# RG-LRU steps moved to GpSimd in a two-layer hybrid decoder step

**Trace summary.** One profiled execution on the slowest core, in us unless ns is written; L12 is line 12 of the kernel. 1 busy time (PEld: TensorE's weight loads), 2 busy tenths in 40 slices (PEclk: granted clock), 3 DMA queues, 4 the chain that ended last, 5 costly groups with the idle time before them and its releaser, 6 DMA issues.

```text
span 3456.0 us, 58413 instructions; the slowest of 8 cores (3422.6 to 3456.0 us)
## 1 busy us (share of the span) xinstructions
PE 2866.5 (83%) x17942; PEld 1661.4 (48%) x17960; DVE 1941.1 (56%) x4126; ACT 1624.2 (47%) x3239; POOL 462.4 (13%) x762
## 2 busy tenths in 40 slices
PE   3876899987799987789988779987667898756988
PEld 2443556444455544355544445554335674423666
DVE  3675264577356468536457716556563656565374
ACT  3774153577244467415267614437442545644252
POOL 2121001022000012100012200001220000221000
PEclk9998999999899999899999989999779999877999
DMA  8573568474565643355544266455457564555654
GB/s 153 97 118 80 104 112 161 84 128 77 121 136 92 118 86 64 80 101 98 119 78 77 43 132 127 86 119 97 116 134 150 99 129 91 99 138 144 123 96 95
DMA packets 115230, 371.51 MB, mean 107 GB/s; under 512 B 12048, under 2 KB 59376, under 8 KB 100336
## 3 DMA queue, kind: packets, MB, share of 16 engines
q0 software_dynamic: 51456, 284.88, 46.9%
q1 hardware_dynamic: 63472, 82.90, 7.5%
HBM read 615.33 MB, written 37.25 MB: 189 GB/s over the span
## 4 chain that ended last, share of the span: by engine, by line
PE 60%; DMA 11%; DVE 10%; ACT 8%; issue 8%; POOL 1%; DVEq 0%; ACTq 0%; SPq 0%; POOLq 0%
PE ps L508 36%; PE ps L1843 9%; DMA R<-w_mg 6%; PE ps L1596 4%; PE ps L914 3%; PE ps L1675 3%; DVE R L1232 2%; PE ps L1184 2%; DMA o_gl<-GF 2%; ACT xT L1273 1%; DMA GF<-sg_s 1%; PE ps L699 1%; DVE R L1227 1%; DMA slab<-ada_t 1%; DVE R L1328 1%
## 5 line engine op out<-in xcount | busy, mean ns | idle before, releaser
L508 PE MATMUL ps<-hT,slab 128*128 128x384 bf16 (+4 forms) x8192 | 1366.1, 326 | 156.9 <-ACT xT L1261 27.9
L508 PEld LDWEIGHTS ps<-hT,slab 128*128 128x128 bf16 x8192 | 801.7, 99 | 698.7 <-issue 254.9
L1794 DVE SCALAR_TENSOR_TENSOR GF<-ps,vecs,GF 128x384 f32<-128x384 f32 (+1 forms) x528 | 301.6, 572 | 211.9 <-ACT GF L1762 142.8
L1843 PE MATMUL ps<-U,slab 128*128 128x384 bf16 (+1 forms) x2112 | 337.2, 319 | 1.3 <-DVE GF L1794 0.8
L1621 DVE SCALAR_TENSOR_TENSOR GF<-GF,ps 128x384 f32<-128x384 f32 (+1 forms) x192 | 101.3, 531 | 421.4 <-PE ps L1596 359.7
L1762 ACT ACTIVATE GF<-ps,vecs 128x384 f32<-128x384 f32 (+1 forms) x264 | 171.5, 651 | 315.9 <-PE ps L508 314.1
L1577 ACT ACTIVATE GF<-ps 128x384 f32<-128x384 f32 (+1 forms) x192 | 87.6, 475 | 471.2 <-PE ps L508 410.9
L508 PE MATMUL ps<-hT,R 128*128 128x384 bf16 (+1 forms) x1152 | 201.9, 337 | 101.3 <-DMA R<-w_mg 101.0
L1232 DVE SCALAR_TENSOR_TENSOR R<-ps,vecs,R 128x384 f32<-128x384 f32 (+1 forms) x432 | 247.4, 573 | 47.5 <-DVE R L1236 1.4
L705 ACT ACTIVATE xb<-xT 128x384 bf16<-128x384 f32 (+1 forms) x192 | 96.4, 504 | 363.7 <-DVE xT L1651 301.8
L1843 PEld LDWEIGHTS ps<-U,slab 128*128 128x128 bf16 x2112 | 206.8, 98 | 121.1 <-issue 5.3
(11 more groups left out here) (197 smaller groups left out, 3547.1 us busy)
## 6 DMA issues: line engine op xcount, KB each, us to landing
slab<-w_up POOLq DMA_DIRECT2D x66, 1024.0 KB, 8.8
slab<-w_dn POOLq DMA_DIRECT2D x48, 704.0 KB, 6.9
slab<-w_qv POOLq DMA_DIRECT2D x32, 1024.0 KB, 11.2
slab<-w_ab POOLq DMA_DIRECT2D x48, 640.0 KB, 8.7
slab<-w_xl POOLq DMA_DIRECT2D x24, 992.0 KB, 9.4
slab<-w_gl POOLq DMA_DIRECT2D x24, 992.0 KB, 12.8
R<-w_mg POOLq DMA_DIRECT2D x36, 512.0 KB, 11.2
GF<-sg_s SPq DMA_DIRECT2D x64, 256.0 KB, 3.6
```

What stands on the lines that cost most here:

```text
L508: mm = e.matmul(out[:, :w], lhsT=wv[:, k, col0:col0 + 128], rhs=src[:, k, c0:c0 + w], start=k == 0, stop=k == kc - 1)
L1794: op = e.scalar_tensor_tensor(out=cv[:, :pw], in0=ps[:, j:j + pw], scalar=wj, in1=cv[:, :pw], op0=MUL, op1=ADD)
L1843: mm = e.matmul(ps[:, :w], lhsT=wv[:, k, :], rhs=actT[g][:, k, c0:c0 + w], start=k == 0, stop=k == 21)
```

**Timings so far.**

- time, median of 3: 3559.17 us (3472.0 to 3825.12)
- profiled execution: 3457.5 us
- its span, slowest core: 3456.0 us (others from 3422.6)
- busy in the span: PE / DVE / ACT / POOL: 2866.5 / 1941.1 / 1624.2 / 462.4 us
- busy in the stage 1190 to 1420 us: PE / DVE / ACT / POOL: 186.72 / 169.33 / 163.36 / 47.62 us
- chain that ended last, whole span: PE 60%, DMA 11%, DVE 10%, ACT 8%, issue 8%, POOL 1%

**Reference program.**

```python
def _rg_lru(x, h0, wa, ba, wx, bx, lam, reset_first):
    ...
    r = jax.nn.sigmoid(jnp.einsum('btnc,ncd->btnd', xb, wa.astype(jnp.float32)).reshape(B, T, W) + ba)
    i = jax.nn.sigmoid(jnp.einsum('btnc,ncd->btnd', xb, wx.astype(jnp.float32)).reshape(B, T, W) + bx)
    log_a = -LRU_C * r * jax.nn.softplus(-lam.astype(jnp.float32))   # log(sigmoid(L)^(c r))
    a = jnp.exp(log_a)
    mult = jnp.sqrt(-jnp.expm1(2.0 * log_a))                          # sqrt(1 - a^2)
    if reset_first:  # sequence start at position 0 (Griffin reset)
        mult = mult.at[:, 0].set(1.0)
    A, Bc = lax.associative_scan(_lin_combine, (a, mult * i * x32), axis=1)
    h = A * h0.astype(jnp.float32)[:, None] + Bc
    return h, h[:, -1]
...
    # in the mixer
    xc, new_conv = _causal_conv(xl, conv_buf, p['lru_conv_w'], p['lru_conv_b'])
    hl, h_last = _rg_lru(xc, h0, p['lru_wa'], p['lru_ba'], p['lru_wx'], p['lru_bx'], p['lru_lambda'], reset_first)
    yA = hl.astype(h.dtype) * jax.nn.gelu(gl)
```

**Change tried.** The second exponential on ACT goes; Pool squares the decay instead (M = T*T), and the square root on ACT reads that, with scale and bias of a quarter, so that it yields half the root. Pool forms I*XC and then I*XC + XC, and one DVE product replaces two. The product of state and gelu goes from DVE to Pool except in the eighth unit. Pool's steps stand in its program behind the Sbf steps and ahead of the next unit's cast.

```diff
--- before.py
+++ after.py
@@ -276,6 +276,7 @@
         junk = sb("junk", (128, 256), BF16)
         warm = sb("warm", (128, 64))
         epsc = sb("epsc", (128, 1))
+        quart = sb("quart", (128, 1))
         banks = Banks([ctx.enter_context(nc.psum_tensor("ps%d" % i, [128, 512], F32))[:, :] for i in range(8)])
 
 
@@ -306,6 +307,10 @@
 
         def ntile(g):
             return GROUPS[g][1] + (1 if smp(g) else 0)
+
+        def ya_sig(u):
+
+            return lru_pool if u < 7 else lru_dve
 
         def unit(u):
             return u // 2, u % 2
@@ -465,12 +470,12 @@
                         s0bs.give((l, h, q), gla_pe, l, g, "oS", h, q)
             for u in range(8):
                 for ci in range(3):
-                    XCs.give((l, g, u, ci), lru_dve, l, g, "yA", u, ci)
+                    XCs.give((l, g, u, ci), ya_sig(u), l, g, "yA", u, ci)
                     xbs.give(("xcb", l, g, u, ci), lru_pe, l, g, "i", u, 2)
                     Ts.give((l, g, u, ci), lru_dve, l, g, "scan", u, ci)
                     Ms.give((l, g, u, ci), lru_dve, l, g, "scan", u, ci)
-                    Is.give((l, g, u, ci), lru_dve, l, g, "m1", u, ci)
-                    Gs.give((l, g, u, ci), lru_dve, l, g, "yA", u, ci)
+                    Is.give((l, g, u, ci), lru_dve, l, g, "m2", u, ci)
+                    Gs.give((l, g, u, ci), ya_sig(u), l, g, "yA", u, ci)
                     if BLOCKS[g][u % 2][3]:
                         xps.give((l, g, u, ci), lru_dve, l, g, "conv", u, ci)
             if not smp(g):
@@ -525,6 +530,7 @@
             e.memset(maskS[:], 1.0).then_inc(*konst.up("s0"))
             e.memset(M16[:], 1.0).then_inc(*konst.up("m0"))
             e.memset(Rp[:], 1.0).then_inc(*konst.up("rp0"))
+            e.memset(quart[:], 0.25).then_inc(*konst.up("quart"))
             e.memset(epsc[:], EPS).then_inc(*konst.up("eps"))
             e.wait_ge(*konst.at("eps"))
             e.tensor_copy(out=identb[:], in_=identf).then_inc(*konst.up("ib"))
@@ -1280,10 +1286,7 @@
             e.wait_ge(*lru_act.at(l, g, "tr", u, 2))
             for ci in range(3):
                 c = 3 * g3 + ci
-                T, M = Ts.of(l, g, u, ci), Ms.of(l, g, u, ci)
-                wait_if(e, Ms.before(l, g, u, ci))
-                e.activation(out=M[:, :w], in_=T[:, :w], func=AF.Exp, scale=dr[:, 12 + c:13 + c], bias=dr[:, 12 + c:13 + c]).then_inc(*lru_act.up(l, g, "em", u, ci))
-                e.wait_ge(*lru_act.at(l, g, "em", u, ci))
+                T = Ts.of(l, g, u, ci)
                 e.activation(out=T[:, :w], in_=T[:, :w], func=AF.Exp, scale=dr[:, c:c + 1], bias=dr[:, c:c + 1]).then_inc(*lru_act.up(l, g, "ea", u, ci))
                 if after:
                     after(ci)
@@ -1292,7 +1295,8 @@
             w = BLOCKS[g][u % 2][1]
             for ci in range(3):
                 M = Ms.of(l, g, u, ci)
-                e.activation(out=M[:, :w], in_=M[:, :w], func=AF.Sqrt, scale=-1.0, bias=1.0).then_inc(*lru_act.up(l, g, "sq", u, ci))
+                e.wait_ge(*lru_pool.at(l, g, "mm", u, ci))
+                e.activation(out=M[:, :w], in_=M[:, :w], func=AF.Sqrt, scale=-0.25, bias=quart[:, 0:1]).then_inc(*lru_act.up(l, g, "sq", u, ci))
 
         def dve_scan(e, l, g, u, ci):
             g3, b = unit(u)
@@ -1301,11 +1305,10 @@
             T, M, I_, G, xc = [r.of(l, g, u, ci) for r in (Ts, Ms, Is, Gs, XCs)]
             e.wait_ge(*lru_act.at(l, g, "sq", u, ci))
             if g == 0 and b == 0:
-                e.memset(M[:, 0:1], 1.0).then_inc(*lru_dve.up(l, g, "one", u, ci))
+                e.memset(M[:, 0:1], 0.5).then_inc(*lru_dve.up(l, g, "one", u, ci))
                 e.wait_ge(*lru_dve.at(l, g, "one", u, ci))
-            e.scalar_tensor_tensor(out=M[:, :w], in0=I_[:, :w], scalar=1.0, in1=M[:, :w], op0=ADD, op1=MUL).then_inc(*lru_dve.up(l, g, "m1", u, ci))
-            e.wait_ge(*lru_dve.at(l, g, "m1", u, ci))
-            e.scalar_tensor_tensor(out=M[:, :w], in0=M[:, :w], scalar=0.5, in1=xc[:, :w], op0=MUL, op1=MUL).then_inc(*lru_dve.up(l, g, "m2", u, ci))
+            e.wait_ge(*lru_pool.at(l, g, "ix", u, ci))
+            e.tensor_tensor(out=M[:, :w], in0=I_[:, :w], in1=M[:, :w], op=MUL).then_inc(*lru_dve.up(l, g, "m2", u, ci))
             e.wait_ge(*lru_pool.at(l, g, "xcb", u, ci))
             if sw:
                 a3, b3 = v3(T[:, pw:w], 8), v3(M[:, pw:w], 8)
@@ -1331,8 +1334,37 @@
             e.tensor_copy(out=HS[l][:, c:c + 1], in_=xc[:, pw - 1:pw]).then_inc(*lru_dve.up(l, g, "hs", u, ci))
             if sw:
                 e.tensor_copy(out=lhs_t[:, c, :], in_=v3(xc[:, pw:w], 8)[:, :, 7]).then_inc(*lru_dve.up(l, g, "lho", u, ci))
-            e.wait_ge(*lru_act.at(l, g, "ge", u, ci))
-            e.tensor_tensor(out=yAT[g][:, c, c0:c0 + w], in0=xc[:, :w], in1=G[:, :w], op=MUL).then_inc(*lru_dve.up(l, g, "yA", u, ci))
+            if ya_sig(u) is lru_dve:
+                e.wait_ge(*lru_act.at(l, g, "ge", u, ci))
+                e.tensor_tensor(out=yAT[g][:, c, c0:c0 + w], in0=xc[:, :w], in1=G[:, :w], op=MUL).then_inc(*lru_dve.up(l, g, "yA", u, ci))
+
+
+        def pool_ix(e, l, g, u):
+            w = BLOCKS[g][u % 2][1]
+            for ci in range(3):
+                I_ = Is.of(l, g, u, ci)
+                e.wait_ge(*lru_act.at(l, g, "ti", u, ci))
+                e.tensor_tensor(out=I_[:, :w], in0=I_[:, :w], in1=XCs.of(l, g, u, ci)[:, :w], op=MUL).then_inc(*lru_pool.up(l, g, "ix0", u, ci))
+            for ci in range(3):
+                I_ = Is.of(l, g, u, ci)
+                e.wait_ge(*lru_pool.at(l, g, "ix0", u, ci))
+                e.tensor_tensor(out=I_[:, :w], in0=I_[:, :w], in1=XCs.of(l, g, u, ci)[:, :w], op=ADD).then_inc(*lru_pool.up(l, g, "ix", u, ci))
+
+        def pool_sq(e, l, g, u):
+            w = BLOCKS[g][u % 2][1]
+            for ci in range(3):
+                T, M = Ts.of(l, g, u, ci), Ms.of(l, g, u, ci)
+                wait_if(e, Ms.before(l, g, u, ci))
+                e.wait_ge(*lru_act.at(l, g, "ea", u, ci))
+                e.tensor_tensor(out=M[:, :w], in0=T[:, :w], in1=T[:, :w], op=MUL).then_inc(*lru_pool.up(l, g, "mm", u, ci))
+
+        def pool_yA(e, l, g, u, ci):
+            g3, b = unit(u)
+            c0, w, pw, sw = BLOCKS[g][b]
+            c = 3 * g3 + ci
+            e.wait_ge(*lru_dve.at(l, g, "lho" if sw else "hs", u, ci))
+            e.tensor_tensor(out=yAT[g][:, c, c0:c0 + w], in0=XCs.of(l, g, u, ci)[:, :w], in1=Gs.of(l, g, u, ci)[:, :w],
+                            op=MUL).then_inc(*lru_pool.up(l, g, "yA", u, ci))
 
 
         def pe_branches(e, l, g):
@@ -1491,8 +1523,10 @@
                         pool_mod(e, l, h)
 
             pool_xcb(e, l, g, 0)
+            pool_xcb(e, l, g, 1)
+            pool_ix(e, l, g, 0)
+            pool_sq(e, l, g, 0)
             put("xl1")
-            pool_xcb(e, l, g, 1)
             put("v1")
             put("gl1")
             if not smp(g):
@@ -1501,8 +1535,11 @@
             for u in range(1, 8):
                 for h in heads_s(g, u - 1):
                     pool_sample(e, l, g, h, range(4, 8))
+                pool_yA(e, l, g, u - 1, 0)
                 for t in tiles_at(g, u):
                     pool_Sb(e, l, g, t)
+                for ci in (1, 2):
+                    pool_yA(e, l, g, u - 1, ci)
                 if u == 1:
                     put("og0")
                     if smp(g):
@@ -1515,7 +1552,9 @@
                 elif u == 5:
                     put("ab0")
                     put("ab1")
-                elif u == 7:
+                pool_ix(e, l, g, u)
+                pool_sq(e, l, g, u)
+                if u == 7:
                     if not smp(g):
                         put("ab2")
                     put("ab3")
@@ -1592,7 +1631,8 @@
                 wv = tiled_view(t, 0, 0, 12)
                 for k in range(12):
                     if m == 0 and k in (0, 9):
-                        e.wait_ge(*lru_dve.at(l, g, "yA", (4 if k == 0 else 6) + b, 2))
+                        for u in (4 + b,) if k == 0 else (6,) if b == 0 else (6, 7):
+                            e.wait_ge(*ya_sig(u).at(l, g, "yA", u, 2))
                     mm = e.matmul(PA[:, :w], lhsT=wv[:, k, :], rhs=yAT[g][:, k, c0:c0 + w], start=k == 0, stop=k == 11)
                 mm.then_inc(*mrg_pe.up(l, g, "A", m, b))
                 PB, was = banks.take("all", ("B", l, g, m, b), mrg_dve, l, g, "B", m, b)
```

**Predicted.** The prediction took no single engine to bound a unit, the chain passing through DVE, PE and ACT. From 3472 us, 40 us of gain less some 5 us for longer DVE operations left about 3435 us, range 3365 to 3530.

**Outcome.** Slower: a run takes 2.0% more time than it did.

The changed kernel took 3603.01 us, median of 4 (3527.48 to 3892.04), beside 3515.59 us, median of 4, for the kernel before. The ratio is 1.0196, with a 95% interval of 1.0125 to 1.0266: slower by about 2%, some 68 us. The profiled execution took 3530.72 us, its slowest core 3529.2 us, where before it was 3457.5 and 3456.0 us.

What follows compares the result with a forecast made beforehand.

Steps and rivals of the forecast that it cites:

- The price of a Pool operation: Pool's twelve tensor-tensor operations per unit: 0.8 to 1.0 us each, 10 to 12 us more per unit.
- Pool had the time: Pool in each RG-LRU unit: about 18 of 24 us busy after the change, so the work still fits.
- where ACT leads, nothing: Stretch from tanh to the last square root: no gain, the root ending near 1347 us, as before at 1347.2.
- in the sample stages no gain: Mixer stages with samples: Pool also waits for state loads there, so no gain was counted.
- DVE's relief: Units where DVE leads, four stages without samples: about 3 us per unit, 10 us per stage, 40 us in all.
- Longer DVE operations: DVE operations beside a busy Pool, with rows reaching 1.3 and 1.6 us: take back some 5 us.
- The other side: If Pool's operations take 1.2 us or more, ACT-led units wait 2.8 us longer: about 3535 us; over 2% slower: 0.19.

**Why the prediction was wrong.**

The prediction was 3435 us, a little faster; the kernel came out 1.96% slower.

**The main cause.** The moved steps wait in Pool's in-order program behind work that they don't depend on, and ACT, in order too, waits for them and holds up everything behind it. There are two such waits, and with both taken away, by putting the squares ahead of the input products and sums and by giving the gelu a sixth tile, the kernel took 0.9933 of the time before, although Pool did all the same work. With the order alone it took 1.002, with the tile alone 1.0117, with neither 1.0196. With yA back on DVE, which halves the first wait and ends the second, it took 1.0027.

**The first wait: the square root for the square.** 100 us of ACT's time on one core, 74 of them in the four stages without samples; 2.4 us with the squares first. It carries the loss in those four stages: 46.0 us above the kernel before as changed, 17.6 us below it with the order turned.

**The second wait: the gelu for yA.** Some 66 us of ACT's time on one core, in eight waits of up to 14.6 us, all in the two sample stages. Pool's yA frees the tile that the gelu of the next unit writes. The yA that it waits for, the first of its unit, stands in Pool's program not behind the Sbf steps but ahead of them, right behind the casts of the sample states, which wait for loads. While ACT stood, PE lacked the bank for the next sample product, which the next load in turn needed. With the sixth tile the sample stages fell from 27.4 to 3.4 us above the kernel before.

**A smaller part: DVE held up beside Pool.** In each sample stage of the changed kernel a copy on DVE, 0.19 us long before, took 5.1 to 5.6 us while Pool ran its input products and sums, and it lay on the chain that ended last on every core: some 11 us. With the squares moved ahead, the same copy took 10 us, and the sample stages came to 33.3 us above the kernel before. This is read from the traces; no run removed it alone.

**What was right.** The price of a Pool operation: 0.8 to 1.0 us was estimated, 1.0 us for product, sum and yA and 0.8 us for the square was measured. Pool had the time: 952 us busy of 3529. The stretch from tanh to the square root was named as the place where ACT leads, with Pool's six operations in it.

**The step that failed first: "where ACT leads, nothing".** The prediction let the last root end as long after tanh as before. It summed Pool's operations (5.4 us and the first square) and left the table load of the square root out of the sum. In the trace of one unit the load, 1.28 us, stands behind the wait for the square; Pool began 0.8 us after tanh, behind the last yA; the six took 5.7 us. So it was 10.3 us from the last tanh to the last root, not 9.3 us. Another 1.3 us came behind it in this unit. PE, without a bank until ACT's silu, stood for 2.61 us and came back at a granted clock of 0.50 (1.2 GHz): nine matmuls in 2.73 us. In the kernel before, at the same point of another unit, it stood for 1.69 us and came back at 1.00 (2.4 GHz), with as many in 1.42 us. The unit became 26.7 us long, from 24.4. In the four stages without samples the change cost 46.0 us, where a gain of 40 us was forecast.

**The step that failed next: "in the sample stages no gain", and no loss.** Pool's wait for state loads was named and priced at nothing, and what yA frees was not looked at. The loss there, 27.4 us in two stages, is as large per stage as anywhere.

**The gain was oversized.** 40 us were booked for DVE's relief in the four stages without samples. With both waits taken away these four gained 21.5 us. With the squares back on ACT and DVE just as relieved, they gained nothing (6.9 us longer). With only the squares on Pool and DVE with all its old work, they gained 6.0 us. So DVE's relief alone bought nothing there, ACT's saved exponential alone a little, and most of the gain came only with both; why was not taken apart.

**Longer DVE operations were booked at 5 us,** in the wrong place. The mean of the scans went from 952 to 1006 ns; with the squares moved ahead it was 1021 ns, and the four stages without samples were still 17.6 us shorter than before, so the longer scans are not what slowed those. What a busy Pool cost DVE lay in the sample stages, in the held copies above: some 11 us on the chain.

**The other side, as the prediction put it,** was Pool operations of 1.2 us or more beside DVE, 3535 us. The time is near that by luck: Pool's operations were not slow. The Trainium skill, "GPSIMD Engine Reference", section Specifications, says that Pool shares its memory interfaces with the vector engine. The trace agrees: a scan of 1.02 us took 1.65 us beside Pool's yA.

**What stays open.** With both waits removed the sample stages are still 0.8 us above the kernel before in all, and with only the squares on Pool 16.2 us below it. For some 10 of these 17 us the traces offer a reason, the copy that takes about 10 us beside Pool's operations in the first of these kernels and not in the second. It was not tried by itself, nor which of Pool's operations holds the copy. The clock's part in the loss was read from the trace and not tried by itself either.

**What to carry to other kernels.**

An idle engine is not a free engine: a step moved to it starts when everything ahead of it in that engine's program is done, so ask of each moved step what stands ahead, who waits for it and how soon, and put the result that another engine waits for first. Ask also what the moved step frees, since its last reader now decides when the buffer can be written again. Before booking a gain for less work on a busy engine, try it by one part: here one exponential fewer on ACT gave 0.9%, and two DVE operations fewer per tile, with the exponential kept, gave nothing in the stages without samples. And look at the longest operations of the relieved engine, not only at their mean: one short copy held beside the newly busy engine can lie on the chain.

**What the runs showed of the hardware.**

- ACT's table load of 1.28 us is held by the wait of the activation that it precedes: idle 2.52 us, then the load, then the root. Started ahead of the wait, the load would have fitted into those 2.52 us.
- Pool's tensor-tensor operation on 384 float32 elements takes 0.99 us with two input tiles and 0.82 us with one tile as both inputs. The Trainium skill, "GPSIMD Engine Reference", section Elementwise — side-by-side cycle accounting, gives 4497 ns for an add of 2048 float32 elements; in proportion that is an estimate of 0.84 us, and the runs have somewhat more for two tiles.
- A DVE copy of 128x128 bf16 elements, 0.19 us in the kernel before, took 5.1 to 5.6 us in the changed kernel and up to 10.4 us with the squares ahead of the input operations, while Pool ran tensor-tensor operations one after another. With yA back on DVE a scan of 0.75 us took 9.9 us or more in a sample stage, on seven cores. With only the squares on Pool the copy took 0.34 us in the mean.
- PE idled 2.61 us, and the matmuls behind that ran at a granted clock of 0.50 (1.2 GHz); in the kernel before, at the same point of a unit, it idled 1.69 us, and they ran at 1.00 (2.4 GHz).
